# Final layer normalisation of a decoder step moved from behind the expert loop into it, one pair late

## The chip, the cores and the metric

One core of a Trainium2 chip runs the whole program. The metric is the device time in microseconds (us) of one launch, and the kernel before is timed by the median of three runs. Its trace comes from one more, profiled execution; the span in it runs from the first to the last recorded instruction.

## The reference

One step of a hybrid decoder with one layer, for 512 prompt rows and 64 sample rows (576 tokens, model width 1024). Attention, a gated linear attention and their merge come first; then `h = LN1(alpha*h + mix)`, and last the part that the change touches:

```python
    # h = LN2(alpha*h + HierMoE(h)); alpha = 2 ** 0.25
    g_idx = jnp.argmax(g_logits, axis=-1)              # one of 4 groups of 8 experts
    top_v, top_i = lax.top_k(e_in, TOP_K)              # 2 experts of that group
    w = jax.nn.softmax(top_v, axis=-1) * jnp.max(g_prob, axis=-1, keepdims=True)
    e_glob = g_idx[:, None] * EXP_PER_GROUP + top_i
    for e in range(N_EXPERTS):                         # 32
        he = jax.nn.silu(t @ w_g[e]) * (t @ w_u[e])    # 1024 -> 256
        y = y + combine[:, e:e + 1] * (he @ w_d[e])    # 256 -> 1024
```

LN2 subtracts a row's mean, divides by the root of its variance plus 1e-5, and applies `ln2_g` and `ln2_b`. A token has two experts, both of one group, and its output row needs both.

## The kernel before

Up to about 640 us in the trace the kernel computes everything ahead of the experts; the change leaves that alone but for a copy of the inputs. Then DVE builds tables from the router's choices (`L1565` to `L1648`): `tbi[:, 0]` says for each pair of experts and each of 128 partitions which token's row to fetch, `tbi[:, 1]` where in `expert_rows` its result goes, `tbw` its weight. A place without a token holds an index out of bounds, and the indirect DMA skips its row.

The expert loop works on pairs. Pair g holds experts 2g and 2g + 1, 64 partitions each. There are 15 unrolled pairs (`FIXED`) and a loop with a count read from `lst` for the rest; here it turns once, for pair 15, so that there are 16 pairs. The engines run side by side and each keeps its written order, with semaphores between them.

- SP streams the weights: for each pair 4 MB of gate and up weights (`gate_up_part`, `L580`) and 2 MB of down weights (`down_in`, `L588`), into three slots (`NSLOT`), each freed by the matmuls of the pair three before.
- POOL issues the indirect DMAs: `gather` fetches h's rows into one of four `Xg`, `send` (`L743`) writes the one buffer `Yt` to `expert_rows` in DRAM, in one of two places for each token.
- PE: `turn_x` transposes a gathered pair (`L2099`), `gate_up` (`L2114`) multiplies by the gate and up weights in two halves, `turn_a` (`L2124`) transposes the activation, `down` (`L2138`) multiplies by the down weights.
- ACT and DVE share the copies out of PSUM into `XT` (`drain_xt`, `L1077` and `L1652`). ACT computes the SiLU (`silu`, `L1087`) and copies the turned activation (`drain_at`, `L1091`). DVE multiplies gate by up (`gate`, `L1658`) and forms weight times result plus half of alpha times h in two halves (`scaled`, `L1666` and `L1668`), which may overwrite `Yt` only when the last send has landed.

PE turns a pair's rows two pairs ahead: `turn_x(g + 2)` stands between `turn_a(g)` and `down(g)`, and pair 15's comes in the iteration of pair 13. Behind the loop, when the last send has landed (`loop_done`), SP loads `y0` and `y1` back in five tiles of up to 128 tokens (`L649`, `L650`). For each tile DVE adds both and sums (`L1694`), ACT squares and takes the root (`L1113`, `L1115`), DVE normalises in two passes (`L1699`, `L1705`), and SP writes the tile out (`L654`).

## Time and profile before

| | us |
|---|---|
| median of 3 runs | 941.45 (941.17 to 942.42) |
| the profiled execution | 940.79 |
| its span | 939.0 |
| PE busy in the span | 823.9 (88%) |
| DVE busy | 408.7 (44%) |
| ACT busy | 276.3 (29%) |
| POOL busy | 73.9 (8%) |

The page cuts the span into 40 slices of 23.5 us and gives for each the busy share of each engine in tenths, the granted TensorE clock, the mean share of the 16 DMA engines and the GB/s that they moved. Besides it the chain of waits is used, which goes back from the last instruction to what released it; the timeline, which lists instructions in order of time with the idle time before each and who ended it; and tables of chosen stretches. The expert loop fills the slices from 660 to 905 us; the last one and a half slices are what stands behind it.

### The profile page before, as it was taken

What the parts mean: (1) busy time and instruction counts of PE and PEld (TensorE: products, weight loads), DVE (VectorE), ACT (ScalarE), POOL (GpSimd) and SP (SyncE); (2) the same over time, 40 slices, a digit from 0 to 9 for tenths busy, and PEclk for the clock granted to TensorE, in tenths of its full rate; (3) what the DMA queues carried; (4) which work ended last, traced back from release to release, by engine and by line L of the source; (5) the groups of instructions that cost most, each with busy time, mean ns of one, the idle gap of its engine ahead of it and who ended that gap; (6) DMA issues with size and microseconds to landing.
All of it is one profiled execution on the core that took longest, in us unless ns stands there. A gap on an engine that the chain in (4) does not pass through costs nothing.

```text
span 939.0 us, 12914 instructions
## 1 busy us (share of the span) xinstructions
PE 823.9 (88%) x5348; PEld 641.1 (68%) x5348; DVE 408.7 (44%) x790; ACT 276.3 (29%) x532; POOL 73.9 (8%) x96
## 2 busy tenths in 40 slices
PE   2899999998999999999999989997999887677840
PEld 2799999876778878899999988877533332222210
DVE  5546634579525555732314156558022212111118
ACT  6476112345324346522222233111211111010113
POOL 1203100000001100000000000001011100101010
PEclk8999999998699999999999999998899999999975
DMA  9341622110114342222222165159999999999936
GB/s 320 103 135 52 224 87 65 46 46 1 45 52 140 99 132 73 90 69 90 68 90 68 46 224 191 45 185 369 365 407 410 414 412 413 415 413 414 414 141 240
DMA packets 75625, 178.74 MB, mean 190 GB/s; under 512 B 8208, under 2 KB 43248, under 8 KB 71328
## 3 DMA queue, kind: packets, MB, share of 16 engines
q1 hardware_dynamic: 64048, 144.47, 41.7%
q0 software_dynamic: 10832, 31.04, 9.4%
q10 hardware_dynamic: 688, 2.43, 0.7%
q8 instruction: 42, 0.69, 0.3%
q14 instruction: 15, 0.12, 0.0%
HBM read 165.34 MB, written 21.36 MB: 199 GB/s over the span
## 4 chain that ended last, share of the span: by engine, by line
PE 64%; SPq 19%; DVE 8%; DMA 3%; ACT 3%; issue 2%; POOL 0%; ACTq 0%; POOLq 0%; DVEq 0%
PE bank L1726 16%; PE bank L1727 15%; PE bank L1728 15%; SPq L580 14%; SPq L588 4%; PE bank L2114 3%; DMA wgu<-in_w_exp_up 2%; PE bank L1936 1%; PE bank L1836 1%; PE bank L1956 1%; PE bank L1965 1%; PE bank L2032 1%; PE bank L2138 1%; PE bank L1949 1%; PE bank L1974 1%
## 5 line engine op out<-in xcount | busy, mean ns | idle before, releaser
L1726 PE MATMUL bank<-hT,ring 128*128 128x288 f32 (+4 forms) x608 | 183.2, 301 | 9.3 <-POOL osb L667 6.7
L1728 PE MATMUL bank<-hT,ring 128*128 128x288 f32 (+4 forms) x608 | 180.8, 297 | 0.0
L2114 PE MATMUL bank<-wgu,XT 128*64 128x512 f32 x512 | 118.6, 610 | 28.9 <-DMA wgu<-in_w_exp_up 27.2
L1726 PEld LDWEIGHTS bank<-hT,ring 128*128 128x128 f32 (+1 forms) x608 | 114.2, 188 | 15.7 <-issue 12.1
L1728 PEld LDWEIGHTS bank<-hT,ring 128*128 128x128 f32 (+1 forms) x608 | 114.4, 188 | 0.6
L2114 PEld LDWEIGHTS bank<-wgu,XT 128*64 128x64 f32 x512 | 38.1, 140 | 106.9 <-issue 81.1
L1172 DVE TENSOR_TENSOR ring<-ring,ring 128x2048 fp32r<-128x2048 f32 (+2 forms) x32 | 66.9, 2091 | 98.3 <-ACT ring L830 98.2
L830 ACT ACTIVATE ring<-ring 128x2048 fp32r<-128x2048 f32 (+2 forms) x32 | 55.1, 1724 | 108.8 <-PE bank L1728 108.8
L2138 PE MATMUL bank<-wd,aT 128*64 128x512 f32 x256 | 58.5, 597 | 14.5 <-issue 12.9
L1727 PE MATMUL bank<-hlo_r,ring 128*128 128x288 f32 x240 | 70.7, 295 | 0.0
L1727 PE MATMUL bank<-osb,ring 128*128 128x296 f32 (+4 forms) x224 | 67.9, 303 | 0.0
L1658 DVE TENSOR_TENSOR act<-bank,sil 128x256 f32<-128x256 f32 x16 | 6.8, 425 | 136.9 <-PE bank L2124 122.7
L1087 ACT ACTIVATE sil<-bank 128x256 f32<-128x256 f32 x16 | 6.2, 384 | 185.8 <-PE bank L2114 185.8
L1726 PE MATMUL bank<-ring,hT 128*128 128x256 f32 (+3 forms) x200 | 57.4, 287 | 0.4 <-ACT hlo_ln L991 0.4
L1727 PE MATMUL bank<-ring,hT 128*128 128x256 f32 (+3 forms) x200 | 56.0, 280 | 0.0
L2138 PEld LDWEIGHTS bank<-wd,aT 128*64 128x64 f32 x256 | 19.2, 136 | 42.3 <-issue 40.7
L1727 PEld LDWEIGHTS bank<-hlo_r,ring 128*128 128x128 f32 x240 | 45.2, 188 | 0.0
L1728 PE MATMUL bank<-ring,osb 128*128 128x256 f32 (+3 forms) x160 | 44.1, 277 | 0.0
L1727 PE MATMUL bank<-hlo_ln,ring 128*128 128x288 f32 x144 | 42.6, 296 | 0.0
L1727 PEld LDWEIGHTS bank<-osb,ring 128*128 128x128 f32 (+1 forms) x224 | 42.1, 188 | 0.6
L1726 PEld LDWEIGHTS bank<-ring,hT 128*128 128x128 f32 (+1 forms) x200 | 36.8, 184 | 5.0 <-issue 3.3
L1728 PE MATMUL bank<-gv,ring 128*128 128x288 f32 x128 | 37.7, 295 | 0.0
(361 smaller groups left out, 1532.3 us busy)
## 6 DMA issues: line engine op xcount, KB each, us to landing
wgu<-in_w_exp_gate SPq DMA_DIRECT2D x64, 512.0 KB, 16.1
wgu<-in_w_exp_up SPq DMA_DIRECT2D x64, 512.0 KB, 16.9
wd<-in_w_exp_down SPq DMA_DIRECT2D x32, 1024.0 KB, 17.6
ring<-in_w_in SPq DMA_DIRECT2D x17, 1024.0 KB, 5.1
ring<-in_w_in SPq DMA_DIRECT2D x8, 512.0 KB, 4.5
s<-in_state_gla POOLq DMA_DIRECT2D x4, 1024.0 KB, 6.1
out<-s POOLq DMA_DIRECT2D x4, 1024.0 KB, 5.1
ring<-in_w_gla_br SPq DMA_DIRECT2D x4, 1024.0 KB, 5.2
```

The lines of the kernel that those rows point to most:

```text
L580: sp.dma_start(wgu[n][a][:, half, kcs], src).then_inc((wg_in if part == 0 else wg_in2)[n], 16)
L588: sp.dma_start(wd[n][a][:, :, :], A["w_exp_down"][0][e, :, :].rearrange("e (p k) n -> p (e k) n", p=P))\
L830: act.activation(dst, src, ACT.Copy).then_inc(w_hi, 1)
L1172: dve.tensor_tensor(dst, src, high, ALU.subtract).then_inc(w_split, 1)
L1726: pe.matmul(out, sh, mh, start=first, stop=False)
L1727: pe.matmul(out, sh, ml, start=False, stop=False)
L1728: return pe.matmul(out, sl, mh, start=False, stop=last)
L1836: ins = pe.matmul(bk[:, c:c + 256], q, kT[rows, (a - 1) * P:(a + 1) * P], start=True, stop=True)
L1936: ins = pe.matmul(bk[:, 0:HV], kem[r:r + 64, b, c // 2, :], gv[r:r + 64, c // 2, gcol], start=True, stop=True)
L1949: pe.matmul(bk[:, 0:HV], am[:, b, i * P:i * P + P], gv[:, i, gcol], start=True, stop=False)
L2114: ins = pe.matmul(bk[t, :].rearrange("p (h f) -> p h f", h=2), XT[:, kc, t], wgu[n][a][:, :, kc, :], start=(kc == 0), stop=(kc == KC - 1))
L2138: ins = pe.matmul(psum[5 + half][t, :], aT[:, kc, t], wd[n][a][:, kc, 512 * half:512 * half + 512], start=(kc == 0), stop=(kc == 1))
```

## The change

- A pair holds experts g and g + 16, so a token's two experts always lie in two pairs, a first and a second one.
- `send` writes only the rows of a token's first pair, to `first_rows`, with one place for each token. `previous` fetches these rows for the pair that is a token's second one, into one of two buffers `Pv`.
- One pair later DVE adds the pair's `Yt` to `Pv` (`added`), ACT forms the sum of squares in two halves and the root (`squares`), DVE normalises into one of two buffers `Ut` (`normal`), and POOL writes the finished rows straight to the two outputs with two indirect DMAs (`finish`). The stage behind the loop is gone, but for the last pair's share of it.
- Two further columns of `tbi` say which rows are second ones, and where in which output they go. `first_rows` is filled once with the inputs, early in the kernel.
- Pair 15's rows are gathered as before, but its `turn_x` and `drain_xt` stand at the head of the loop with the count, behind `down(14)`. There DVE has the pair's `gate` ahead of `added`, `normal`, a copy of `Pv[1]` to `Pv[0]`, and `scaled`. SP waits in the loop until `finish` has landed.
- An expert with more than 64 rows would get a further pair of its own of 128 rows, instead of half a pair; there is none with these inputs.

```diff
-MAX_PAIRS = 25
+MAX_PAIRS = 33
 FIXED = 15
 NSLOT = 3
 COLS = MAX_PAIRS + 1
-NX, NY = 4, 1
+NX, NY, NP = 4, 1, 2
 ROUND = 12582912.0
...
-        y_d = nc.dram_tensor("expert_rows", [2 * TQ, D], f32, kind="Internal").ap()
+        y_d = nc.dram_tensor("first_rows", [TQ, D], f32, kind="Internal").ap()
...
             def expert(g, a):
-                return slice(2 * g + a, 2 * g + a + 1)
+                return slice(g + 16 * a, g + 16 * a + 1)
...
                 pair_gate_up_in(g, both)
                 pair_down_in(g, both)
-
-            sp.wait_ge(loop_done, 1)
-            for i in range(TILES):
-                r = ROWS[i]
...
-                sp.dma_start(dst, y0[0:ROWS[i], i, :]).then_inc(y_out, 16)
+                sp.wait_ge(rows_out[0], g * 32 + (32 * ((FIXED - 1) // 2 + 1) - 32 * FIXED))
...
+            sp.wait_ge(rows_out[1], 32 * ((FIXED - 1) // 2 + 1))
...
+            pool.dma_start(y_d[0:SEQ, :], A["x_prompt"][0]).then_inc(y_set, 16)
+            pool.dma_start(y_d[SEQ:TQ, :], A["x_sample"].rearrange("b t d -> (b t) d")).then_inc(y_set, 16)
...
+            def previous(g, rows):
+
+                n, k = y_place(g - 1) if isinstance(g, int) else (FIXED % NY, g + (FIXED // NY - FIXED - 1))
+                pool.wait_ge(y_sent[n], k * 16 + 16)
+                hold(g)
+                n, k = prev_place(g)
+                pool.indirect_dma_start(out=Pv[n], out_offset=None, in_=y_d[:, :],
+                                        in_offset=bass.IndirectOffsetOnAxis(ap=rows, axis=0),
+                                        bounds_check=TQ - 1, oob_is_err=False).then_inc(prev_in[n], 16)
+
+            def finish(after, rows, prompt, sample, n):
+
+                if rows is lng:
+                    pool.wait_ge(ln_in, 96)
+                else:
+                    pool.wait_ge(z_ready, after)
+                    hold(after)
+                pool.indirect_dma_start(out=O[0][0], out_offset=bass.IndirectOffsetOnAxis(ap=prompt, axis=0), in_=rows,
+                                        in_offset=None, bounds_check=SEQ - 1, oob_is_err=False).then_inc(rows_out[n], 16)
+                pool.indirect_dma_start(out=O[1].rearrange("b t d -> (b t) d"),
+                                        out_offset=bass.IndirectOffsetOnAxis(ap=sample, axis=0), in_=rows,
+                                        in_offset=None, bounds_check=NS - 1, oob_is_err=False).then_inc(rows_out[n], 16)
...
                 send(g, tbi[:, 1, g:g + 1])
                 if g + NX <= FIXED:
                     gather(g + NX, tbi[:, 0, g + NX:g + NX + 1])
+                if g == 0:
+                    pool.wait_ge(finish_ready, 1)
+                if g:
+                    finish(g, Ut[(g - 1) % 2] if g > 1 else lng, tbi[:, 2, g - 1:g], tbi[:, 3, g - 1:g], (g - 1) % 2)
+                if g + 1 < FIXED:
+                    previous(g + 1, tbi[:, 2, g + 1:g + 2])
             pairs = pool.value_load(lst[0:1, 128:129], min_val=FIXED + 1, max_val=MAX_PAIRS)
             with pool.Fori(FIXED, pairs) as g:
                 n, k = x_place(g)
                 pool.wait_ge(gathered[n], k * 16 + 16)
                 wait_y_free(pool, g)
                 hold(g)
-                pool.tensor_copy(idx[:, :, :], tbi[:, :, bass.ds(g, 2)]).then_inc(idx_ready, 1)
+                pool.wait_ge(rows_out[0], g * 32 + (32 * ((FIXED - 1) // 2) - 32 * FIXED))
+                hold(g)
+                pool.wait_ge(pv_moved, g)
+                hold(g)
+                pool.tensor_copy(idx[:, :, :], tbi[:, :, bass.ds(g - 1, 3)]).then_inc(idx_ready, 1)
                 pool.wait_ge(idx_ready, g + (1 - FIXED))
                 hold(g)
-                send(g, idx[:, 1, 0:1])
-                gather(g + 1, idx[:, 0, 1:2])
...
+                previous(g, idx[:, 2, 1:2])
+                finish(g, Ut[0], idx[:, 2, 0:1], idx[:, 3, 0:1], 0)
+                send(g, idx[:, 1, 1:2])
+                gather(g + 1, idx[:, 0, 2:3])
+            finish(pairs, Ut[1], idx[:, 2, 1:2], idx[:, 3, 1:2], 1)
...
+            def squares(g, pv):
+
+                step(act.activation(epsc[:, 1:2], epsc[:, 0:1], ACT.Sqrt), g, 1)
+                act.wait_ge(z_sum, g)
+                for x in range(2):
+                    step(act.activation(last_bank[:, :], pv[:, 512 * x:512 * x + 512], ACT.Square, bias=z_stat[:, 0:1],
+                                        accum_out=z_stat[:, 1 + x:2 + x]), g, 2 + x)
+                step(act.activation(z_stat[:, 4:5], z_stat[:, 1:2], ACT.Identity, scale=1.0 / D, bias=epsc[:, 0:1]), g, 4)
+                act.activation(z_stat[:, 5:6], z_stat[:, 2:3], ACT.Sqrt, scale=1.0 / D, bias=z_stat[:, 4:5]).then_inc(z_sq, 1)
+                step(act.activation(epsc[:, 1:2], epsc[:, 0:1], ACT.Silu), g, 5)
+                act.sem_inc(act_held, 1)
...
-                if g + 2 <= FIXED:
+                if g + 2 < FIXED:
                     drain_xt(g + 2)
+                if g > 1:
+                    squares(g, Pv[prev_place(g - 1)[0]])
             act.wait_ge(list_ready, 1)
             pairs = act.value_load(lst[0:1, 128:129], min_val=FIXED + 1, max_val=MAX_PAIRS)
             with act.Fori(FIXED, pairs) as g:
+                drain_xt(g)
                 silu(g)
                 drain_at(g)
-                drain_xt(g + 1)
-
-            link(act.activation(epsc[:, 1:2], epsc[:, 0:1], ACT.Sqrt))
...
+                squares(g, Pv[0])
+            squares(pairs, Pv[0])
...
-            for n in range(2):
-                pair_values(n, n).then_inc(hot_ready, 1)
+            pair_values(0, 0).then_inc(hot_ready, 1)
+            for k in range(2):
+                ins = dve.tensor_tensor(R["e10"][:, 5 * k:5 * k + 5], R["pair"][:, 5 * k:5 * k + 5],
+                                        R["pair"][:, 5 - 5 * k:10 - 5 * k], ALU.is_lt)
+            link(ins)
+            link(dve.tensor_tensor(R["val"][:, 10:20], R["val"][:, 0:10], R["e10"], ALU.mult))
+            pair_values(1, 1).then_inc(hot_ready, 1)
...
+            dve.tensor_scalar(tbi[:, 0:2, :].rearrange("p c g -> p (c g)"), bank(key)[:, 0:2 * COLS], float(PAD_ROW), None,
+                              ALU.add).then_inc(tb_ready, 1)
...
+            link(dve.scalar_tensor_tensor(second, rows[:, 0:COLS], float(PAD_ROW), rows[:, COLS:2 * COLS], ALU.add, ALU.subtract))
+            dve.tensor_copy(tbi[:, 2, :], second)
+            link(dve.tensor_scalar(prompt, second, float(SEQ), float(2 * PAD_ROW), ALU.is_lt, ALU.mult))
+            dve.scalar_tensor_tensor(tbi[:, 3, :], second, -float(SEQ), prompt, ALU.add, ALU.add).then_inc(finish_ready, 1)
+            link(dve.tensor_scalar(lst[0:1, 128:129], R["inc"][0:1, 31:32], float(FIXED + 1), None, ALU.add))
...
+            def added(g, pv):
+
+                dve.wait_ge(y_rows, g)
+                dve.scalar_tensor_tensor(pv, pv, 1.0, Yt[:, 0, :], ALU.mult, ALU.add, accum_out=z_stat[:, 3:4])\
+                   .then_inc(z_added, 1)
+                dve.wait_ge(z_added, g)
+                dve.tensor_scalar(z_stat[:, 0:1], z_stat[:, 3:4], -1.0 / D, None, ALU.mult).then_inc(z_sum, 1)
+
+            def normal(g, pv, rows):
+
+                dve.wait_ge(z_sum, g)
+                dve.scalar_tensor_tensor(rows, pv, z_stat[:, 0:1], lng, ALU.add, ALU.mult).then_inc(u_done, 1)
+                dve.wait_ge(z_sq, g)
+                dve.reciprocal(z_stat[:, 6:7], z_stat[:, 5:6]).then_inc(z_rstd, 1)
+                dve.wait_ge(z_rstd, g)
+                dve.wait_ge(u_done, g)
+                dve.scalar_tensor_tensor(rows, rows, z_stat[:, 6:7], lnb, ALU.mult, ALU.add).then_inc(z_ready, 1)
...
             drain_xt(0)
             gate(0)
             drain_xt(1)
+            dve.wait_ge(ln_in, 96)
+            for n in range(NP):
+                dve.memset(Pv[n], 0.0)
             for g in range(FIXED):
                 if g + 1 < FIXED:
                     gate(g + 1)
-                if g + 2 <= FIXED:
+                if g + 2 < FIXED:
                     drain_xt(g + 2)
+                pv = Pv[prev_place(g - 1)[0]]
+                if g > 1:
+                    wait_previous(dve, g - 1)
+                    added(g, pv)
                 scaled(g, tbw[:, g:g + 1])
+                if g > 1:
+                    if g > 3:
+                        dve.wait_ge(rows_out[(g - 1) % 2], 32 * ((g - 1) // 2))
+                    normal(g, pv, Ut[(g - 1) % 2])
             pairs = dve.value_load(lst[0:1, 128:129], min_val=FIXED + 1, max_val=MAX_PAIRS)
             with dve.Fori(FIXED, pairs) as g:
+                drain_xt(g)
                 dve.wait_ge(y_rows, g)
                 dve.tensor_copy(wsel[:, 0:1], tbw[:, bass.ds(g, 1)]).then_inc(w_ready, 1)
                 gate(g)
                 dve.wait_ge(w_ready, g + (1 - FIXED))
+                wait_previous(dve, FIXED - 1)
+                dve.wait_ge(pv_moved, g)
+                added(g, Pv[0])
+                dve.wait_ge(rows_out[0], g * 32 + (32 * ((FIXED - 1) // 2) - 32 * FIXED))
+                normal(g, Pv[0], Ut[0])
+                wait_previous(dve, g)
+                dve.tensor_copy(Pv[0], Pv[1]).then_inc(pv_moved, 1)
                 scaled(g, wsel[:, 0:1])
-                drain_xt(g + 1)
-
-            dve.wait_ge(ln_in, 96)
-            for i in range(TILES + 1):
...
+            dve.wait_ge(pv_moved, pairs)
+            added(pairs, Pv[0])
+            dve.wait_ge(rows_out[1], 32 * ((FIXED - 1) // 2))
+            normal(pairs, Pv[0], Ut[1])
...
                 if g + 1 < FIXED:
                     gate_up(g + 1)
                 turn_a(g)
-                if g + 2 <= FIXED:
+                if g + 2 < FIXED:
                     turn_x(g + 2)
                 down(g)
             pe.wait_ge(list_ready, 1)
             pairs = pe.value_load(lst[0:1, 128:129], min_val=FIXED + 1, max_val=MAX_PAIRS)
             with pe.Fori(FIXED, pairs) as g:
+                turn_x(g)
                 gate_up(g)
                 turn_a(g)
                 down(g)
-                turn_x(g + 1)
```

## Rows read from the trace of the kernel before

**Rows 1.** the page's 40 slices of 23.5 us: DMA share in tenths, GB/s

```profile
DMA  9341622110114342222222165159999999999936
...
GB/s 320 103 135 52 224 87 65 46 46 1 45 52 140 99 132 73 90 69 90 68 90 68 46 224 191 45 185 369 365 407 410 414 412 413 415 413 414 414 141 240
```

**Rows 2.** stretches: start:end, length, PE, PEld, DVE, ACT, POOL busy, PEclk, DMA share, GB/s

```profile
735.00:750.00 15.00, 11.80 (x56) 4.49 (x54) 2.62 (x4) 2.31 (x4) 3.84 (x4) 0.95 1.02 412
...
760.00:765.00 5.00, 3.65 (x16) 1.26 (x16) 1.50 (x2) 0.61 (x1) 0.00 (x0) 1.00 1.02 409
...
870.00:880.00 10.00, 7.86 (x40) 3.19 (x38) 1.12 (x2) 2.31 (x4) 0.00 (x0) 1.00 1.01 417
...
895.00:900.00 5.00, 4.45 (x14) 1.12 (x10) 0.09 (x1) 0.38 (x1) 0.00 (x0) 0.66 0.36 145
```

**Rows 3.** chain that ended last, its end: start, length, what

```profile
876.12 17.93 DMA wgu<-in_w_exp_up
...
901.56 3.67 PE bank L2138 x16
...
910.55 4.58 DMA y<-expert_rows
```

**Rows 4.** timeline, 876 to 922 us: start, length, engine, line, operation, idle before

```profile
876.47 1.06 PE L2099 MATMUL bank<-const,Xg 128*128 128x128 f32 x8
...
881.97 0.75 DVE L1668 SCALAR_TENSOR_TENSOR Yt<-bank,tbw,Xg 128x512 f32<-128x512 f32 x1 [0.87 <-PE bank L2138]
...
883.52 1.00 POOL L743 DMA_INDIRECT expert_rows<-Yt,tbi  x1 [15.05 <-DVE Yt L1668]
...
891.65 0.75 DVE L1666 SCALAR_TENSOR_TENSOR Yt<-bank,tbw,Xg 128x512 f32<-128x512 f32 x1 [8.93 <-DMA expert_rows<-Yt,tbi]
...
894.10 5.35 PE L2114 MATMUL bank<-wgu,XT 128*64 128x512 f32 x16 [2.12 <-DMA wgu<-in_w_exp_up]
...
899.91 0.42 DVE L1658 TENSOR_TENSOR act<-bank,sil 128x256 f32<-128x256 f32 x1 [6.57 <-ACT sil L1087]
...
905.26 0.75 DVE L1668 SCALAR_TENSOR_TENSOR Yt<-bank,wsel,Xg 128x512 f32<-128x512 f32 x1 [0.90 <-PE bank L2138]
...
906.88 0.98 POOL L743 DMA_INDIRECT expert_rows<-Yt,idx  x1 [6.34 <-DVE Yt L1668]
...
913.94 1.28 ACT L1109 ACT_TABLE_LOAD   x1
...
915.23 1.23 DVE L1694 SCALAR_TENSOR_TENSOR y<-y,y 128x1024 f32<-128x1024 f32 x1 [2.16 <-DMA y<-expert_rows]
...
916.75 1.15 ACT L1113 ACTIVATE junk<-y,small 128x1024 f32<-128x1024 f32 x1 [1.31 <-DVE small L1696]
...
918.02 0.29 ACT L1115 ACTIVATE small<-small 128x1 f32<-128x1 f32 x1
...
920.83 1.28 DVE L1705 SCALAR_TENSOR_TENSOR y<-y,small,lnb 128x1024 f32<-128x1024 f32 x1
```

**Rows 5.** DMA view, q0: packets, MB, share; 735-750, 870-880, 884-893, 909.35-910.3 us

```profile
q0 software_dynamic: 288, 0.60, 10.3%
...
q0 software_dynamic: 144, 0.36, 9.0%
...
q0 software_dynamic: 144, 0.29, 8.4%
...
q0 software_dynamic: 171, 0.00, 9.2%
```

**Rows 6.** timeline, 649 to 659 us: table steps, and expert 2's first weights

```profile
649.23 0.77 DVE L1608 TENSOR_TENSOR onepair<-rs 128x260 fp32r<-128x260 f32 x2
...
651.58 0.17 DVE L1619 TENSOR_SCALAR rs<-rs 128x5 f32<-128x5 f32 x1
...
658.29 0.33 SPq L580 DMA_DIRECT2D wgu<-in_w_exp_gate  x1
```

**Rows 7.** the sends (tile expert_rows): time from issue to landing

```profile
DMA to landing us min/median/max: 3.0/8.0/10.7
```

More of the change, by code:

```diff
@@ L358, in decoder_kernel @@
         xn_ready = sem("xn_ready")
-        y_sum = sem("y_sum")
-        y_sq = sem("y_sq")
         wrt_in = sem("wrt_in")
@@ L398, in decoder_kernel @@
         rows_moved = sem("rows_moved")
+        y_set = sem("y_set")
+        all_stored, stored = sem("all_stored"), sem("stored")
         max_ready = sem("max_ready")
@@ L723, in _ @@
             pool.wait_ge(h1_stored, 16 * TILES)
+            pool.wait_ge(y_set, 32)
             pool.wait_ge(tb_ready, 1)
```

112 lines of the change are left out of this document (48 added, 64 removed).

## The prediction

> **What bounds the kernel now.** I read the page's slices first. From about 660 us on, the DMA slices stand at 9 and the GB/s slices at 405 to 414 until the two last ones, 141 and 240 [rows 1]. So the expert loop streams its weights with the DMA engines full, and after it comes a stage with a limit of its own. The table of stretches says the same more closely: the DMA share is 1.02, 1.02 and 1.01 in three stretches of the loop, and 0.36 in the one behind it, 895 to 900 [rows 2]. The chain of waits then shows how the end is made: the last up-weights (issued 876.12, landing 894.05), `gate_up(15)`, `down(15)`, the rows' way to DRAM, issued 906.88, and back, landed at 915.13, then one DVE line after the other [rows 3, 4]. Two prices follow: the stream, in which every added packet lengthens the loop, and the tail from the last row of the last pair (905.26 + 0.75 = 906.0, [rows 4]) to the span's end, 939.0: 33.0 us.
>
> How many rows move I take from the reference's router on the given inputs: 1,152 choices, at most 51 for one expert, so 16 pairs before and after. Of the old pairs, 0 to 13 hold 966 rows and pair 13 holds 71, which the trace bears out: 0.29 MB = 71 x 4 KB in q0 in the stretch that holds its send [rows 5].
>
> **Part 1: the front, +0.9 us.** The table path gets three tiny DVE steps (two compares, one product; 0.17 us and a gap of 0.04 each by `L1619`: 0.6 us), and `hot` and two `pair_values` grow from 260 to 340 columns (0.77 us for two before, a third more each: 0.3 us) [rows 6]. Behind them stand the first gather and expert 2's weights, which SP issues when that gather has landed (658.29) [rows 6]. The DMA engines have nothing else to stream there, so the delay passes into the stream. The later DVE steps, for the tables of second rows, fall where DVE waits for the weight table. `y_set` goes out behind the state copies, early on the POOL queue; the DMA slices there stand at 3 and 4 tenths [rows 1], so I cost it at nothing, and at 1 us if a weight chunk has to wait for it.
>
> **Part 2: the stream, +6.5 us.** *Rows.* Before, the sends up to pair 13 fall into the stream: 966 rows. After, with pairs (g, g+16), they are 559 first rows; to them come 425 rows fetched by `previous` for pairs 1 to 13 and 360 rows put out by `finish` for pairs 0 to 12: 378 more. A row costs 0.162 us of one engine (8.4% of 16 x 9 us is 12.1 us; less 73 packets under 512 B at 8.2 ns it is 11.5 us for 71 rows) [rows 5], so 378 x 0.162 / 16 = 3.8 us. *Unused rows.* A row out of bounds still leaves a small packet: in the stretch with the empty gather of "pair 16", 171 packets took 9.2% of 16 x 0.95 us, 8.2 ns each [rows 5]. An indirect DMA leaves 144 packets (128 rows, 16 for its semaphore). The 14 sends have 407 more unused ones, 13 `previous` 1,447, and 26 output DMAs 3,384: 5,240 x 8.2 ns / 16 = 2.7 us. From below, zero, if they slip in beside the weights; from above, 40 ns each: the stretch 735 to 750, with 288 packets of q0, moved 412 GB/s, and 870 to 880, with 144, moved 417 [rows 2, 5]; 1.2% of 15 us, on 16 engines, over the 72 packets more that it has for equal time, is 40 ns. I take 8.2, because 760 to 765, where q0 moved nothing, shows 409 GB/s, less than either [rows 2].
>
> The Trainium skill ("DMA: Bandwidth & Descriptors", Specifications) says that below 512 B the engine does a read-modify-write, which speaks against a change with thousands of such packets. The 8.2 ns per packet show no such cost; the page gives no price, so the sum has none.
>
> **Part 3: the last two pairs, +9.0 us.** On the clock of the trace before, without the shifts above. `turn_x(15)` (1.06 us) no longer stands ahead of `down(13)`, so pair 13's rows are done at 881.7 instead of 882.7. Its send took from 883.52 to 891.65, until `scaled(14)` could overwrite `Yt` [rows 4]; with 21 rows instead of 71 I take 7.5 instead of 8.1, and 0.8 to the issue as before: 890.0. Before, this wait cost nothing, because PE already had `XT` for pair 15. Now it has a follower: behind `scaled(14)` (1.5) stands `normal(14)` (two passes of 1.28 by `L1705`, a reciprocal, gaps: 2.9), then the copy of `drain_xt(15)` (0.7, from `L1668`'s 0.75 for as much out of PSUM, and 0.3 for the loop's entry), and only then may `gate_up(15)` start: 895.4, where its second half started at 894.10 [rows 4]. It lasts two halves, 2 x 3.67 by `L2138`'s equal count of matmuls in the chain, plus something for the clock: before, PE idle for 2.1 us ahead of that half, the granted clock was 0.66 of full in 895 to 900, so 1.2 GHz for a part of it, and the half took 5.35 [rows 2 to 4], 1.7 more. With a gap of some 6 us I take one and a half such losses, 2.5 us (bounds 0 and 7.3, all of it at 1.2 GHz): end 905.2 instead of 899.45.
>
> Then, ahead of `scaled(15)` on DVE: `gate` (0.9, as 899.91 + 0.42 stood to 899.45: 906.1), `added` (1.23 and its mean, 1.5: 907.6), the first pass of `normal` beside ACT's table load (1.28 and 0.2, behind `drain_at`, some 0.8 after the gate: 908.4), two half squares (half of 1.15 and 0.3 for the sum and a wait, 0.87 each: 910.1), two tiny steps at 0.29 (910.8), reciprocal and second pass (1.6: 912.4), and the copy `Pv[0] <- Pv[1]`, which no row shows (0.75, `L1668`'s price of half as many elements, to 1.5; I take 0.9) [rows 4]. `scaled(15)` is done at 915.0, 9.0 us later than before. Where ACT waits, nothing but `squares` queues behind it.
>
> The Trainium skill ("ScalarE: Activation LUTs", What ACT_TABLE_LOAD costs) states 1283 ns for a table load and about 1380 ns of drain with it. The load here took 1.28 us, and DVE's sum and ACT's next step start right behind it at 915.23, with no drain after it; by the page's figure this part would be 10.4 instead of 9.0.
>
> **Part 4: the tail, 33.0 becomes 10.7.** From `y_rows(16)`: loop exit 0.3, `added` 1.5, its wait 0.1, two half squares 1.8, two tiny steps 0.7, reciprocal and last pass 1.6 (the table is loaded in the wait); then POOL: 0.9 to the issue (905.26 + 0.75 to 906.88), 1.3 until the second output DMA's issue, 2.5 to its landing (the fastest send took 3.0 with 87 rows; this one has 13) [rows 4, 7]. `send(15)` and the empty gather are issued while DVE normalises: 22.3 us less.
>
> **Covered in the loop.** Per pair DVE gets some 5 us, ACT 6, POOL three issues more; a pair takes 16.0 us there (POOL's 15.05 of idle and 1.00 of issue at one send, [rows 4]), and `gate(g + 1)` stands ahead of all of it on DVE. The cover is gone in the first iterations, where PE sets the pace; there the stream is not waiting for PE (DMA share still full), so I cost this at nothing, and at some 2 us if it shows.
>
> **Sum.** +0.9 +6.5 +9.0 -22.3 = -5.9 us. The profiled execution took 940.79 us (span 939.0), the median of the three runs is 941.45; from the median: 935.55, say 935.6.
>
> **Rivals.** (a) *The added packets ride free*: part 2 falls away, 929.1. The share of 1.02 speaks against it. (b) *Unused rows are dear*: at 40 ns each they cost 13.1 us instead of 2.7, 946.0, slower than before. Place: the DMA engines in the loop. It ends slower once they cost over 26 ns (2.7 + 5.9 us over 5,240 packets). For it: the drop from 417 to 412. Against it: 409 GB/s in 760 to 765, with nothing in q0 [rows 2]. (c) *The round trip of the rows becomes the loop*: `scaled(g)`, send, `previous(g + 1)` and `added(g + 2)` span two pairs, 32.1 us; with two landings of 8.0 [rows 7] and 4.2 between them it takes 20.2. It decides from landings of 14.0; at 17 a pair would be 19.1 long, 12 x 3.1 = 37 us more, 973. The longest send so far took 10.7. (d) *The end does not stall*: if pair 13's send lands 5 us earlier and the clock holds, part 3 shrinks to about 4: 930.6.
>
> **How the numbers follow.** Forecast 0.60 (own range 932 to 939.5), a 0.13, d 0.10, b 0.12, c 0.05. The range reaches down to (a) and (d) and up into (b), with copy, clock and packets between their bounds: 928.5 to 942; 0.11 of (b) and (c) lie above it, some 0.05 of (a) and (d) below. A measurement tells 0.2%, 1.9 us, from no change: below 939.6 lie the forecast (all but 0.08 of it), a and d: 0.75; within 1.9 us that 0.08 and half of b: 0.14; above, the other half and c: 0.11.
>
> **What would show it.** Stream: last weights land 6 to 9 us later than 894.05, with q0's packets up and the share at 1.0. Part 3: PE idle ahead of `gate_up(15)`, released by DVE's or ACT's `XT`, not by DMA. Tail: 10 to 11 us from the last `Yt` to the end. Wrong if the loop's period grows past 18 us, or DVE waits for `Pv` in it.

## The result: slower by 0.44%, and the profile after

| | before | after |
|---|---|---|
| median, us | 941.8 | 946.4 |
| ratio to before, 95% interval | 1 | 1.0044 (1.0029 to 1.0058) |
| profiled execution, us | 940.79 | 947.28 |
| its span, us | 939.0 | 945.4 |

The forecast was 935.6 with a range to 942.0, so the sign was wrong and the time lies outside the range. Between the two profiled executions the difference is +6.5 us, 1.9 more than between the medians; where that comes from is shown below.

The page of the kernel after: span, DMA share and GB/s in 40 slices of 23.6 us, as [rows 1].

```profile
span 945.4 us, 13272 instructions
...
DMA  9351623110114342222232165159999999999940
GB/s 317 125 204 55 203 85 89 45 46 1 45 51 139 96 134 73 89 68 90 68 90 72 41 228 184 45 210 346 360 410 404 410 412 407 408 409 402 408 169 26
```

The stream is still full (share 9, 402 to 412 GB/s against 407 to 415 before). The last slice moves 26 GB/s where before it moved 240: the five tiles' fetch and store behind the loop are gone, as the change says.

The end of the chain that ended last (start, length, what), as [rows 3]:

```profile
897.13 7.92 DMA first_rows<-Yt,tbi
...
909.98 9.55 PE bank L2201 x32
...
932.85 1.29 DVE Ut L1751
935.60 1.69 POOLq L240
```

The chain no longer ends in normalisation: it ends in GpSimd's queue, on line 240, which opens the block and stands here for its end. The trace's record of that instruction is a DRAIN, an instruction with which GpSimd closes the block, from 935.60 to 945.21. The chain stops at 937.29 with GpSimd's last counted instruction, because the profile does not count a DRAIN as busy; the span goes on to 945.4. No step of the prediction has that row.

The timeline of the same stretch, as [rows 4]: VectorE's, GpSimd's and PE's rows one after the other.

```profile
905.13 0.75 DVE L1730 SCALAR_TENSOR_TENSOR Yt<-bank,tbw,Xg 128x512 f32<-128x512 f32 x1 [4.86 <-DMA first_rows<-Yt,tbi]
...
907.84 1.28 DVE L1751 SCALAR_TENSOR_TENSOR Ut<-Ut,small,lnb 128x1024 f32<-128x1024 f32 x1
909.04 0.68 DVE L1716 COPY XT<-bank 128x512 f32<-128x512 f32 x1
...
926.67 0.69 DVE L1789 COPY Pv<-Pv 128x1024 f32<-128x1024 f32 x1
...
927.93 0.74 DVE L1732 SCALAR_TENSOR_TENSOR Yt<-bank,wsel,Xg 128x512 f32<-128x512 f32 x1
...
936.31 0.98 POOL L777 DMA_INDIRECT out<-Ut,idx  x1 [0.31 <-issue]
...
909.98 9.53 PE L2201 MATMUL bank<-wgu,XT 128*64 128x512 f32 x32 [7.62 <-DVE XT L1716]
```

`scaled(14)` waits 4.86 us for `send(13)`; `normal(14)` and the copy of XT follow; `gate_up(15)` waits 7.62 us for that copy, not for weights. The last row is done at 927.93 + 0.74 = 928.67, where before it was 906.0.

So the difference of the profiles divides up as follows. "Ahead of the table" is the first gather's start, 658.71 against 654.91, less the table path. The last up-weights landed at 908.44 by the trace's landing records, against 894.05 before; less the 3.8 by which the stream began late, that is 10.6. "Tail" is the time from the end of the last `Yt` operation to the span's end.

```
us                                        predicted   measured
ahead of the table (unchanged work)             0       +2.9
table path                                   +0.9       +0.9
stream, to the last up-weights' landing      +6.5      +10.6
from there to the last Yt                    +9.0       +8.3
tail, last Yt to the span's end             -22.3      -16.2
sum                                          -5.9       +6.5
```

### The profile page after: what moved, and what is told of

The parts are those of the page before. It is cut to its first block, busy times and chain, and to the rows that moved or that the text cites. A ratio compares the mean times of both kernels' runs of the same rounds, so it can differ in the third digit from the quotient of the medians.

```text
span 945.4 us, 13272 instructions
## 1 busy us (share of the span) xinstructions
PE 828.1 (88%) x5340; PEld 643.8 (68%) x5340; DVE 449.4 (48%) x858; ACT 343.4 (36%) x663; POOL 127.3 (13%) x145
## 4 chain that ended last, share of the span: by engine, by line
PE 62%; SPq 17%; DVE 8%; DMA 6%; ACT 3%; issue 2%; POOL 0%; POOLq 0%; DVEq 0%; ACTq 0%
PE bank L1813 15%; PE bank L1814 15%; PE bank L1815 15%; SPq L594 13%; SPq L602 4%; PE bank L2201 4%; DMA wgu<-in_w_exp_up 2%; PE bank L2023 1%; DMA ring<-in_w_out 1%; PE bank L1923 1%; DMA first_rows<-Yt,tbi 1%; DMA ring<-in_w_q 1%; PE bank L2043 1%; PE bank L2052 1%; PE bank L2119 1%
## 5 line engine op out<-in xcount | busy, mean ns | idle before, releaser
L2201 PE MATMUL bank<-wgu,XT 128*64 128x512 f32 x512 | 122.5, 628 | 41.1 <-DMA wgu<-in_w_exp_up 31.8
L1813 PEld LDWEIGHTS bank<-hT,ring 128*128 128x128 f32 (+1 forms) x608 | 115.3, 190 | 15.9 <-issue 12.4
```

The source lines that it names most:

```text
L1813: pe.matmul(out, sh, mh, start=first, stop=False)
L2201: ins = pe.matmul(bk[t, :].rearrange("p (h f) -> p h f", h=2), XT[:, kc, t], wgu[n][a][:, :, kc, :], start=(kc == 0), stop=(kc == KC - 1))
```

## The experiments

All ratios are to the kernel before; differences in us are of the medians, and where the ratios give another figure, both stand. The stretches are read from the traces' rows; the first table gathers four moments of each profiled execution (first gather's start, ends of the last Yt operation of pairs 12, 14 and 15) and the span.

```
us                     gather(0)   Yt(12)   Yt(14)   Yt(15)    span
before                    654.91   866.66   893.06   906.01   939.0
e2_before_drain           655.39   867.19   893.44   904.86   943.5
e3_before_unused          656.79   872.11   898.78   912.11   944.9
e6_pairing                655.53   870.53   896.73   910.11   942.8
e10_before_mid_drain      655.55   868.08   894.74   907.40   940.7
after                     658.71   878.89   906.54   928.67   945.4
e4_yset_late              660.32   880.30   909.00   931.25   948.2
e7_rows_out               656.38   872.62   898.80   920.63   937.4
e1_xt_early               658.14   878.85   906.72   922.40   939.2
e5_mid_drain              656.35   875.87   906.85   920.43   931.2
e8_after_drain            656.55   878.54   910.63   933.57   944.3
e9_act_xt                 657.80   878.40   909.94   932.15   942.9
e11_early_drains          657.62   877.95   906.71   924.70   935.6
e12_scaled_first          656.05   876.65   905.09   920.95   935.4
```

### The late rows of pair 15: e1_xt_early

PE's lines; ScalarE and VectorE have the same two edits with `drain_xt`.

```
-                if g + 2 < FIXED:
+                if g + 2 <= FIXED:
                     turn_x(g + 2)
...
             with pe.Fori(FIXED, pairs) as g:
-                turn_x(g)
                 gate_up(g)
```

> The changed kernel with pair 15's rows turned and drained in the loop two pairs earlier, as in the kernel before, and no turning at the head of the last loop (left out: the turning of a 17th and later pairs' rows, which these inputs do not have). Theory (the ending's own +9 us in front of y_rows(16) came from XT(15) waiting behind send(13), scaled(14) and normal(14)): in the changed kernel's trace gate_up(15) started 7.6 us after its weights could have let it, so here it starts when the last chunk lands (about 908 in that trace instead of 910.0, and with only the chunks left that the lag of the stream leaves), the fp32 matmuls run at 2.4 GHz, y_rows(16) comes 5 to 7 us earlier and the time is 939.5 to 941.5, that is 0.998 to 1.000 of the kernel before. Rival (scaled(14) and normal(14) are the wait and XT is only where it shows; what follows gate_up(15) on VectorE, added, normal and copy, then sets the end): 944 to 947, no change from the changed kernel (1.0025 to 1.0055).

Measured: 940.9 us, 0.9986 (0.9973 to 0.9999), 5.5 us under the change's 946.4. The timeline shows the two halves of `gate_up(15)`:

```profile
902.92 3.60 PE L2199 MATMUL bank<-wgu,XT 128*64 128x512 f32 x16
...
908.20 3.65 PE L2199 MATMUL bank<-wgu,XT 128*64 128x512 f32 x16 [1.68 <-DMA wgu<-in_w_exp_up]
```

The second half now waits for the weights, as before the change. In the change's trace these landed at 908.44, only 1.5 us ahead of the 909.98 at which `gate_up(15)` started; the rest of the gain is the first half, which is done here while the second one's weights are on their way, and the clock (3.65 us for a half, 9.53 for the two in the change). The theory held, the rival fell.

### GpSimd's DRAIN: e2_before_drain, e5_mid_drain, e8_after_drain, e10_before_mid_drain

The kernel before gets two empty DMAs as GpSimd's last work; first GpSimd's lines, then SP's:

```
             pool.sem_inc(loop_done, 1)
+            pool.wait_ge(y_ready, TILES)
+            for _ in range(2):
+                pool.indirect_dma_start(out=y_d[:, :], out_offset=bass.IndirectOffsetOnAxis(ap=tbi[:, 1, COLS - 1:COLS], axis=0),
+                                        in_=Yt[:, 0, :], in_offset=None,
+                                        bounds_check=2 * TQ - 1, oob_is_err=False).then_inc(empty, 16)
...
             sp.wait_ge(y_out, 16 * TILES)
+            sp.wait_ge(empty, 32)
```

> The kernel before with two indirect DMAs added on GpSimd behind its last normalised rows (y_ready of the fifth tile); their rows are all unused, so they move nothing, and SP waits for them behind its wait for the output. Theory (GpSimd's DRAIN at the end of the program takes 8 us from the issue of the last indirect DMA, as in the changed kernel, where it ended 7.9 us behind it and 6.6 us behind the last landing; in the kernel before it ended at 915.5 under the normalisation): the end moves out by 2 issues (2 us) and a drain of 6 to 8 us, of which the output's own landing hides some 2: +5.5 to +8 us, 947 to 950 us, ratio 1.006 to 1.0085. Rival (only the landing counts, and the changed kernel's last 6.6 us have another cause): the two landings lie within 2 us of the output's own, +0 to +2 us, ratio 1.000 to 1.002.

Measured: 946.6 us, 1.0054 (1.0039 to 1.0069): +5.0, a little under the theory's 5.5 and far over the rival's 2. The last Yt came 1.15 us earlier than before, and the span is 4.5 longer. The chain ends as after the change:

```profile
933.68 1.29 DVE y L1712
936.33 1.73 POOLq L237
```

So two DMAs that move nothing cost 5 us where they are GpSimd's last work. The length was mis-sized: here the DRAIN ended 5.2 us behind the last issue, not 6 to 8. That led to the next one, e1_xt_early with one DRAIN more in the middle of the loop (e8_after_drain: the same in the change itself; e10_before_mid_drain: in the kernel before):

```
+                if g == 12:
+                    pool.drain()
                 if g + 1 < FIXED:
                     previous(g + 1, tbi[:, 2, g + 1:g + 2])
```

> The kernel of e1_xt_early with one DRAIN more on GpSimd, in the pass of pair 12, ahead of previous(13), where GpSimd waits for send(12) anyway (it leaves out what e1_xt_early leaves out). In e1_xt_early the DRAIN of the block's end runs 7.9 us past the end of the last issue and 6.6 us past the landing, behind 80 indirect DMAs; in the kernel before it ran 6.3 us past it behind 33, with the empty ones of e2_before_drain 5.2 us behind 35, in e3_before_unused 9.9 us behind 89. Theory (DRAIN works off what all indirect DMAs since the last DRAIN left behind, some 0.06 us each): with 64 or so of the 80 worked off earlier it ends 4 to 5 us behind the last issue, the time falls by 3 to 4 us to 936.5 to 938.5, ratio 0.995 to 0.997. Rival (it is a fixed price of a DRAIN behind indirect DMAs): no gain, or up to 2 us lost where the DRAIN of the middle holds previous(13) up, 940.5 to 943, ratio 0.999 to 1.0015.

Measured: 934.4 us, 0.9937 (0.9914 to 0.9959), 6.5 under e1_xt_early by the medians, 4.6 by the ratios. From the last Yt to the span's end it takes 10.8 us instead of 16.8; 3 to 4 us were expected. The chain's end, and GpSimd's wait ahead of `previous(13)`, the 13.1 us below, in which the DRAIN of the middle falls (waits of GpSimd: engine, line, releaser, us in all, times, longest):

```profile
924.60 1.29 DVE Ut L1752
927.35 1.70 POOLq L240
```

```profile
POOL Pv L764 <- issue: 14.2, 2, 13.1
```

Part of this wait is there without the DRAIN: `send(12)` landed at 884.97, and `previous(13)` went at 894.64. In the change it went 0.8 us behind that landing, so the DRAIN kept it back by some 9 us.

> The changed kernel, whole, with the one DRAIN more on GpSimd in the pass of pair 12 that e5_mid_drain has. Theory (in e5_mid_drain the DRAIN of the end ran 1.9 us past the last issue instead of 7.9 us, because the DRAIN of the middle had worked off 64 of the 80 indirect DMAs; it is a term of its own, beside the late rows of pair 15): the changed kernel loses the same 6.0 us, 940 to 941.5, ratio 0.998 to 1.000, and its end comes 10 to 11.5 us behind the last Yt instead of 16.7. Rival (e5_mid_drain gained by its stream, which was 1.6 us ahead by its table stage and had TensorE's clock otherwise; the DRAIN is worth 3 to 4 us): 942.5 to 944, ratio 1.001 to 1.0025.

Measured: 943.5 us, 1.0013 (1.0001 to 1.0025): 2.9 us under the change, in the rival's range, but not for its reason. The tail is 10.8 us here too, against 16.8, so the DRAIN is worth 6.0 in the change itself. Yet from Yt(12) to Yt(15) it takes 55.0 us instead of 49.8: the DRAIN of the middle ended at 897.66, and only then could `previous(13)` go. In e5_mid_drain pair 15's rows, turned two pairs earlier, did not wait for it.

> Control: the kernel before with the same DRAIN on GpSimd behind send(12). There the DRAIN of the end lies under the normalisation (it ended at 915.5 of 939.0). Theory (what the DRAIN of the middle gains is the length of the one at the end and nothing else): no change, 941 to 942.5, ratio 0.999 to 1.001, with the DRAIN of the end under 3 us behind the last issue instead of 6.3. Rival (working off the indirect DMAs early makes the stream or the issues faster): 3 us or more gained, ratio under 0.997.

Measured: 942.0 us, 0.9990 (0.9976 to 1.0004): no change, as the theory has it. The records of GpSimd's DRAIN in the traces, with the DMAs that GpSimd issued since its last DRAIN (plain ones and indirect ones), and the DRAIN's end less the end of the last issue:

```
                        DMAs since   last issue ends   DRAIN ends   behind
e10_before_mid_drain             4            910.62       912.25      1.6
e5_mid_drain                    15            929.05       930.96      1.9
e11_early_drains                19            933.34       935.41      2.1
e2_before_drain                 88            938.06       943.28      5.2
after                          135            937.29       945.21      7.9
before                          86            909.24       915.53      6.3
e3_before_unused               142            915.34       925.22      9.9
```

From 15 to 135 DMAs the end moves out by 6.0 us, 0.05 us for each; these 120 are 55 plain ones and 65 indirect ones, and no run separates the two kinds. In e7_rows_out below, with as many DMAs but 425 rows fewer, the DRAIN ended 7.9 us behind as well. The last two rows lie 1 to 2 us above that line; why is not shown, and there the normalisation hides the DRAIN.

In the loop the count does not set how long a DRAIN lasts. The three of e11_early_drains took 13.6, 13.2 and 11.8 us with 81, 20 and 15 DMAs since the one before, and ended 2.5, 0.9 and 0.7 us behind the landing of the last output DMA ahead of them: most of their time passed while GpSimd's own DMAs were still landing beside the weights.

### The stream: e3_before_unused, e6_pairing, e7_rows_out

The DMAs are those of e2_before_drain, with `lnb` as their source and a wait at the end as there:

```
                     gather(g + NX, tbi[:, 0, g + NX:g + NX + 1])
+                if g < FIXED - 1:
+                    for _ in range(4):
+                        pool.indirect_dma_start(out=y_d[:, :],
...
```

> The kernel before with four more indirect DMAs a pair behind each of the first 14 sends, whose rows are all unused: 4 x 14 x 128 = 7,168 small packets and no bytes, against the 5,240 that the change adds. Price by the prediction (8.2 ns of one of 16 engines each, so 7,168 x 8.2 / 16 = 3.7 us): 945 us, ratio 1.0035 to 1.005. By the 9.2 ns that the changed kernel's trace shows: +4.1 us, the same range. Rival (unused rows are dear, 26 to 40 ns each, and explain the missed stream term): +11.6 to +18 us, ratio 1.012 to 1.019. Rival (they ride free beside the weights): +0 to +1 us, ratio 1.000 to 1.001.

Measured: 945.4 us, 1.0037 (1.0024 to 1.0050): +3.8, the prediction's price. In the trace the second half of `gate_up(15)` starts 6.1 us later than before [rows 4], of which 1.9 lie ahead of the first gather:

```profile
900.20 5.35 PE L2123 MATMUL bank<-wgu,XT 128*64 128x512 f32 x16 [1.93 <-DMA wgu<-in_w_exp_up]
```

The expectation counted 7,168 unused rows, but each of the 56 DMAs leaves 16 packets for its semaphore too, as the prediction's own count has it: the trace has 8,064 packets more. 4.2 us for these are 8.3 ns of one engine each, by the times 7.5. Unused rows are not dear, and they are not free.

e6_pairing is the kernel before with the change's pairing alone:

```
-                return slice(2 * g + a, 2 * g + a + 1)
+                return slice(g + 16 * a, g + 16 * a + 1)
...
-            link(dve.tensor_scalar(R["nt"], R["cnt"], 1.0 / 64, ROUND, ALU.mult, ALU.add))
+            link(dve.tensor_scalar(R["nt"], R["cnt"], 1.0 / P, ROUND, ALU.mult, ALU.add))
...
+    first = P * (np.arange(N_EXP) % 16) + 64 * (np.arange(N_EXP) // 16)
+    put("eid", np.tile(first, (P, 1)))
```

> The kernel before with the change's pairing alone: expert e shares a pair with expert e + 16, and a further pair takes all of an expert's further rows; the normalisation stays behind the loop. The rows of all pairs stay the same in number, but the first four pairs, whose gathers the weight stream waits for, hold 282 rows instead of 192, and the last pair 75 instead of 87. Theory (part of the stretch in front of the stream that the prediction missed, +1.6 us in the profiles, is these gathers): 90 more rows of 0.16 us on 16 queues are 0.9 us, so the stream starts 0.7 to 1.5 us later against the first gather, and the time is 942 to 943.2, ratio 1.0005 to 1.0017. Rival (the gathers are hidden or the pairing is free): within 0.3 us, ratio 0.9995 to 1.0005. What is decided here is read from the trace, since the interval of the times is about as wide as the effect.

Measured: 944.7 us, 1.0030 (1.0012 to 1.0048): +2.6. The interval reaches into the theory's range of 1.0005 to 1.0017, so the trace has to decide. The second half of `gate_up(15)` starts at 898.20, 4.1 late, of which 0.6 lie ahead of the first gather: 3.5 us of stream. The first 20 us from the first gather on, in which the first four gathers and the first weights share the queues, and the last 5 us ahead of the landing of the last up-weights (columns as [rows 2]), before:

```profile
654.91:664.91 10.00, 9.51 (x48) 8.86 (x48) 0.96 (x4) 0.45 (x1) 4.11 (x4) 0.59 0.73 230
664.91:674.91 10.00, 8.82 (x44) 4.01 (x46) 1.36 (x3) 4.21 (x6) 0.00 (x0) 1.00 1.03 418
889.05:894.05 5.00, 2.93 (x14) 0.72 (x10) 1.56 (x3) 0.00 (x0) 0.22 (x1) 1.00 0.87 361
```

and with the pairing alone:

```profile
655.53:665.53 10.00, 9.38 (x48) 8.72 (x48) 0.97 (x3) 0.59 (x2) 4.10 (x4) 0.60 0.72 210
665.53:675.53 10.00, 8.96 (x44) 4.02 (x46) 1.22 (x3) 4.16 (x6) 0.00 (x0) 1.00 1.01 402
893.16:898.16 5.00, 2.59 (x14) 0.58 (x8) 1.56 (x3) 0.00 (x0) 0.66 (x1) 1.00 0.49 203
```

At the first gathers, where the theory looked, 0.36 MB are lost, 0.9 us at 410 GB/s, and no more than scatter: in the same 20 us e10_before_mid_drain, with the old pairing, moved 203 and 413 GB/s. The larger part, 0.8 MB or 1.9 us, is lost in the last 5 us, where the DMA share is 0.49 instead of 0.87. Runs with the old pairing have 0.83 to 0.88 there, the change 0.55. So the theory does not explain the 3.5 us. What leaves half of the DMA engines idle there stays open: that the new pairing loads the 16 engines unevenly would fit, but the share is a mean over them, and no run tests it.

e7_rows_out is the change with the output DMAs of the loop pointed at a column of `tbi` that holds unused rows alone:

```
-                    finish(g, Ut[(g - 1) % 2] if g > 1 else lng, tbi[:, 2, g - 1:g], tbi[:, 3, g - 1:g], (g - 1) % 2)
+                    finish(g, Ut[(g - 1) % 2] if g > 1 else lng, tbi[:, 2, COLS - 1:COLS], tbi[:, 3, COLS - 1:COLS], (g - 1) % 2)
```

> The changed kernel with the finishing DMAs of pairs 0 to 13 pointed at the column of unused rows: as many indirect DMAs and packets, but the 425 normalised rows that they write into the outputs stay out (those output rows are left out). With the price of an unused row as e3_before_unused measured it (3.8 us for 7,168, so 0.53 us for each 1,000), this takes the rows alone off the stream. By the prediction's price of a row (0.162 us of one of 16 engines): 425 x 0.162 / 16 = 4.3 us less, plus 0.2 us for the small packets that stand in their place: 942 to 943, ratio 1.0000 to 1.0012. Rival (a row that is written beside the weights costs more, and is the 2.5 us of the stream that the prediction missed): 6 to 7.5 us less, 939 to 940.5, ratio 0.9972 to 0.9988. Rival (other things than rows, the clock or the issue, made the later stream): under 2.5 us less, above 944.

Measured: 939.3 us, 0.9989 (0.9972 to 1.0005), 7.1 under the change by the medians, 5.2 by the ratios. From the first gather to Yt(14) it takes 242.4 us against 247.8: 5.4 less. Of the 425 rows, those of pair 13 do not bear on this stretch, since the change puts them out only behind Yt(14), from 909.93 on; 360 rows do. With 0.2 for the small packets that stand in their place these cost 5.6 us, 0.25 us of one engine each instead of 0.162. That is one pair of executions: e1_xt_early and e4_yset_late, with the change's rows, took 248.6 and 248.7, which would make it 0.28 or 0.29. The times lie in the rival's range: a row that is written beside the weights costs more than its packets' own duration.

### What lay ahead of the stream: e4_yset_late

The two copies that fill `first_rows` with the inputs are issued later:

```
-            pool.dma_start(y_d[0:SEQ, :], A["x_prompt"][0]).then_inc(y_set, 16)
-            pool.dma_start(y_d[SEQ:TQ, :], A["x_sample"].rearrange("b t d -> (b t) d")).then_inc(y_set, 16)
...
                 pool.dma_start(O[7][0][:, g].rearrange("b k v -> k b v"), s0[:, :, :]).then_inc(s0_out, 16)
+            pool.dma_start(y_d[0:SEQ, :], A["x_prompt"][0]).then_inc(y_set, 16)
+            pool.dma_start(y_d[SEQ:TQ, :], A["x_sample"].rearrange("b t d -> (b t) d")).then_inc(y_set, 16)
```

> The changed kernel with the two copies that set the first-rows buffer issued some 330 us later, behind GpSimd's last state output (in a stretch where the core's DMA engines were busy 18 to 35%). Theory (the 2.2 us that the changed kernel's table stage came later, before any changed work, are the copies' collision with the first weights, and the clock that stayed at 1.2 GHz longer for the gap): 942.5 to 945, 1 to 3 us less than the changed kernel, ratio 1.001 to 1.0033 against the kernel before. Rival (that shift is scatter from execution to execution): within 0.7 us of the changed kernel, ratio 1.0037 to 1.0052.

Measured: 947.1 us, 1.0059 (1.0041 to 1.0077), 0.7 over the change: no gain, as the rival has it. Moving the copies took nothing off the 2.9 us. A part of them lies beside a lower granted clock. The change's profile against e7_rows_out's, with the same code in this stretch (columns as [rows 2]):

```profile
25.00:35.00 10.00, 7.58 (x58) 7.42 (x57) 7.52 (x12) 7.33 (x15) 1.29 (x1) 0.84 0.25 79
35.00:45.00 10.00, 10.00 (x72) 9.03 (x72) 3.09 (x9) 3.47 (x9) 6.01 (x8) 0.86 0.23 64
```

```profile
25.00:35.00 10.00, 7.61 (x64) 7.45 (x64) 8.14 (x15) 7.33 (x15) 1.29 (x1) 1.00 0.23 71
35.00:45.00 10.00, 10.00 (x81) 8.41 (x80) 2.69 (x8) 3.35 (x9) 6.03 (x8) 1.00 0.49 153
```

With equal code the first gather started at 656.38 there and at 658.71 in the change's own profile, so 2.3 of the 2.9 us are what one execution differs from the next by; this is enough for the 1.9 us by which the profiles differ more than the medians. In the table above the first gather lies between 656.05 and 658.71 in the eight profiles of the change's front, and between 654.91 and 656.79 in the five of kernels built on the one before. The clock is not all of it: e4_yset_late was granted 1.00 in both stretches and started its first gather at 660.32.

### Both together: e9_act_xt, e11_early_drains, e12_scaled_first

ScalarE's `drain_xt`; VectorE's leaves the last loop.

```
                    .then_inc(xt_act, 1)
+                if not isinstance(g, int):
+                    act.activation(XT[:, 4:8, :], psum[1][:, :].rearrange("p (k c) -> p k c", k=4), ACT.Copy)\
+                       .then_inc(xt_dve, 1)
...
             with dve.Fori(FIXED, pairs) as g:
-                drain_xt(g)
```

> e8_after_drain with one edit more: in the last loop ScalarE takes both halves of XT out of PSUM, so that pair 15's rows do not queue on VectorE behind scaled(14) and normal(14); nothing is left out. Theory (VectorE's order is what made gate_up(15) late, as e1_xt_early's 5.5 us say): gate_up(15) starts when its last weights land, 1.7 us or less behind them, and the time is 934 to 936, ratio 0.9925 to 0.995, as e5_mid_drain. Rival (ScalarE's squares(14), which end near 904 in e1_xt_early, hold XT as long as VectorE did): no gain on e8_after_drain, 940 to 941.5, ratio 0.998 to 1.000.

Measured: 943.7 us, 1.0013 (0.9999 to 1.0026): no gain, and over the range of both. `gate_up(15)` waits for ScalarE now:

```profile
907.87 0.69 ACT L1151 ACTIVATE bank<-Pv,small 128x512 f32<-128x512 f32 x1 [9.90 <-DVE small L1746]
...
914.07 8.91 PE L2205 MATMUL bank<-wgu,XT 128*64 128x512 f32 x32 [12.83 <-ACT XT L1125]
```

ScalarE's squares waited 9.90 us for `added(14)`, and that for `previous(13)`, which the DRAIN of the middle had held until 897.95. That is the mechanism of the rival, made longer by the DRAIN: the gain of the edit was masked by the other one.

In e11_early_drains the DRAIN moves into three earlier passes:

```
-                if g == 12:
+                if g in (4, 8, 11):
                     pool.drain()
```

> e9_act_xt (the whole changed kernel, ScalarE taking both halves of XT in the last loop) with the DRAIN of pair 12's pass replaced by three, in the passes of pairs 4, 8 and 11; nothing is left out. In e8_after_drain and e9_act_xt the DRAIN of the middle held previous(13) until 897.7 and 898.0, some 9 us behind send(12)'s landing, and with it added(14), ScalarE's squares and pair 15's XT (gate_up(15) at 914.1 in e9_act_xt), so what the end gained was given back in front of it. Theory (both terms hold, the late XT with 5.5 us and the DRAIN with 6 us; a DRAIN in an earlier pass is covered by the weights): gate_up(15) starts within 2 us of its last weights, the end lies 10 to 12 us behind the last Yt, and the time is 934 to 937, ratio 0.992 to 0.996. Rival (a DRAIN in any pass costs the stream or the round trip of the rows about what it saves at the end): 940 or more, ratio 0.998 or more.

Measured: 935.6 us, 0.9944 (0.9923 to 0.9965), 10.8 us under the change by the medians, 9.4 by the ratios, and 0.56% under the kernel before, with nothing left out. The tail is 10.9 us, and Yt(14) comes at 906.71, as in e1_xt_early (906.72). `gate_up(15)` still waits for XT, though less:

```profile
906.75 8.78 PE L2205 MATMUL bank<-wgu,XT 128*64 128x512 f32 x32 [4.04 <-ACT XT L1125]
```

In e12_scaled_first `scaled` stands ahead of `normal` in the last loop, otherwise as e11_early_drains:

```
                 added(g, Pv[0])
+                scaled(g, wsel[:, 0:1])
...
                 dve.tensor_copy(Pv[0], Pv[1]).then_inc(pv_moved, 1)
-                scaled(g, wsel[:, 0:1])
```

> e11_early_drains with scaled(g) put ahead of normal(g) and of the copy of Pv in the last loop, so that the last Yt does not wait for the rows of the pair before (the prediction's term for the work ahead of scaled(15)). Theory: in e5_mid_drain and e1_xt_early scaled(15) stood some 3 us behind the end of down(15), of which 1 us was the wait for previous(15) that the last added must still have; the last Yt comes 2 to 3 us earlier, the end 1 to 2 us, 933 to 935.5, ratio 0.9905 to 0.9945, and 0.999 to 0.997 of e11_early_drains. Rival (previous(15), behind the landing of send(14), sets the end either way): the time of e11_early_drains within 0.5 us.

Measured: 937.3 us, 0.9963 (0.9947 to 0.9978), not faster than e11_early_drains; the intervals overlap. The last Yt came 3.75 us earlier (1.6 of it ahead of the first gather), but the last `added` only 0.6, less than that lead:

```profile
922.25 1.28 DVE L1756 SCALAR_TENSOR_TENSOR Ut<-Ut,small,lnb 128x1024 f32<-128x1024 f32 x1
923.45 0.69 DVE L1794 COPY Pv<-Pv 128x1024 f32<-128x1024 f32 x1
924.17 1.23 DVE L1743 SCALAR_TENSOR_TENSOR Pv<-Pv,Yt 128x1024 f32<-128x1024 f32 x1
```

`normal(15)` and the copy now stand on VectorE between `scaled(15)` and the last `added`, which needs both: the sum on VectorE is the same. No gain, as the rival has it, though not for its reason (`previous(15)`): it is VectorE's own order.

## Why the prediction was wrong, step by step

**Part 4, the tail, is the step that failed: it lacked a term.** Its steps were right: from the last Yt to the last landing 10.0 us (SP's queue was free at 938.64), predicted 10.7 to the end of the span. But the span ends with GpSimd's DRAIN, at 945.21. In the kernel before, the same DRAIN ended at 915.53, 23 us ahead of the span's end, beside the normalisation. The change made GpSimd's last DMAs the last work of the kernel and so took away its cover; the prediction looked for the cover of each added edit, but not for that of what was there already. Shown by e2_before_drain (5.0 us with nothing else changed) and e8_after_drain (tail 10.8). From the last `Yt` to the end it took 16.8 us, where the prediction gave 10 to 11 as its sign; the term is worth 6.0 of the miss.

**Part 2, the stream, was mis-sized: 10.6 instead of 6.5.** Its three terms were each measured by themselves. The price of unused rows was right, 2.7 predicted, and by e3_before_unused 5,240 packets cost 2.5 to 2.7. The price of a row was too low: the packets' own durations gave 0.162 us, and by e7_rows_out a written row costs 0.25 us or a little more, so that 378 rows at this price cost 5.9 instead of 3.8. The pairing, costed at nothing beyond the count of rows, cost 3.5 by e6_pairing, of which 1.9 fall into the last 5 us ahead of the last weights' landing; its cause is open. Together that is about 12, of which 10.6 are seen, so the three overlap, or not each of the 378 rows costs what a written one does; no run tells. One reading was off and bears on nothing: the full slices before stand at 407 to 415 GB/s [rows 1], not at 405 to 414.

The Trainium skill ("DMA: Bandwidth & Descriptors", Specifications) names a read-modify-write below 512 B; the 7.5 to 8.3 ns for a packet of an unused row or its semaphore, measured with 8,064 of them, agree with the 8.2 that the prediction took without such a cost.

**Part 1, the table path, was right:** from the issue of `lnb`'s load to the first gather it took 17.28 us instead of 16.39 (predicted +0.9); the rows of GpSimd's waits say the same, 15.9 us of waiting for the table before, and after the change (engine, tile, line, releaser, us in all, times, longest):

```profile
POOL Xg L745 <- DVE tbi L1694: 16.7, 1, 16.7
```

`y_set` was costed at nothing, and moving it brought no gain (e4_yset_late).

**Part 3, the last two pairs, was right in mechanism and size:** 8.3 instead of 9.0 behind the last weights. `send(13)` landed 7.9 us behind its issue (7.5 taken), the order `scaled(14)`, `normal(14)`, XT, `gate_up(15)` is that of the timeline, the clock cost 9.53 - 2 x 3.65 = 2.2 us (2.5 taken), the copy of Pv 0.69 (0.9 taken). PE had been idle for 7.6 us, and the clock granted behind that was 0.51 of full for 5 us, so the lower of its two levels (1.2 GHz), and then 1.00 (columns as [rows 2]):

```profile
910.00:915.00 5.00, 5.00 (x12) 1.48 (x14) 0.00 (x0) 0.00 (x0) 1.92 (x3) 0.51 0.28 105
915.00:920.00 5.00, 4.50 (x22) 1.30 (x18) 0.04 (x1) 0.38 (x1) 1.21 (x2) 1.00 0.22 61
```

e1_xt_early took 5.5 us of this part away. The step ahead of `scaled(15)` is real but was not to be saved by order alone (e12_scaled_first).

**Covered in the loop** held: no row shows VectorE waiting for Pv in the loop, and rival (c) did not come about. Rival (b) had the right side for a wrong reason; its price of 40 ns fell with e3_before_unused, and rival (a) with it. Of rival (d) nothing showed.

## What to carry to other kernels

When work behind a loop is moved into it, ask what else that work was hiding: here the DRAIN of GpSimd at the block's end, which came to light as the last 6 us of the kernel. A price of a row that is read off its packets' own durations can be too low beside a full stream; leaving the rows out, with as many DMAs, measures it. A step that shares an in-order engine with a long wait (XT behind `scaled(14)`) belongs on the engine that is free or two passes earlier. Two edits that each gain may mask one another, so each is first tried alone and its own stretch read.

## What the hardware showed that was not expected

GpSimd's DRAIN at the end of the block grows with the DMAs that GpSimd issued since its last DRAIN: it ended 1.9 us behind the last issue for 15, 7.9 for 135, 0.05 us each on average, whether they moved rows or not. A DRAIN ahead of the end takes that time off the end, but holds GpSimd's queue until its DMAs have landed and somewhat longer: the one in pair 12's pass kept `previous(13)` back by some 9 us, and with only 15 DMAs since the one before a DRAIN still took 11.8 us beside the weights.
